# Boundaries between sub-layers reordered, weight slots exchanged, and small sums and differences moved, in a two-layer decoder trunk

**Profile.** How to read it: one execution, slowest core, us unless ns; L and a number is a source line. 1 busy time by engine, 2 the same in 40 slices (tenths; PEclk the granted TensorE clock), 3 DMA queues, 4 the chain that set the end, 5 groups by cost and what they waited for, 6 DMA issues and landing times.

```text
span 3119.3 us, 40607 instructions
## 1 busy us (share of the span) xinstructions
PE 2929.9 (94%) x16999; PEld 2558.1 (82%) x16999; DVE 1541.3 (49%) x2236; ACT 1005.0 (32%) x1455; POOL 193.1 (6%) x188
## 2 busy tenths in 40 slices
PE   6999898989999988999989989899899999899998
PEld 5888897777788788889988879877777887888897
DVE  5555236777344446542255552477753554453323
ACT  3322124444422323222242221354443232332212
POOL 1000001221100020000000000021211002000000
PEclk7999999999999999999999999999999999999999
DMA  6555331222112233542226542222111232343321
GB/s 238 176 189 189 109 96 61 61 62 68 41 55 82 81 127 104 189 135 95 97 88 195 186 167 89 88 62 75 51 52 41 68 95 81 109 122 95 102 89 55
DMA packets 358854, 324.53 MB, mean 104 GB/s; under 512 B 12300, under 2 KB 305552, under 8 KB 357776
## 3 DMA queue, kind: packets, MB, share of 16 engines
q1 hardware_dynamic: 357136, 319.77, 32.4%
q10 hardware_dynamic: 1536, 2.16, 0.2%
HBM read 313.43 MB, written 6.29 MB: 102 GB/s over the span
## 4 chain that ended last, share of the span: by engine, by line
PE 85%; DVE 7%; ACT 3%; issue 2%; POOL 0%; ACTq 0%; DVEq 0%; POOLq 0%
PE PS L769 25%; PE PS L771 24%; PE PS L770 24%; PE PS L973 2%; PE PS L786 2%; DVE WL L1573 1%; PE PS L1048 1%; PE PS L1010 1%; PE PS L1070 1%; PE PS L1034 1%; PE PS L1025 1%; PE PS L1022 1%; PE PS L832 1%; ACT WH L1164 1%; PE PS L779 1%
## 5 line engine op out<-in xcount | busy, mean ns | idle before, releaser
L769 PE MATMUL PS<-HH,WH 128*128 128x512 f32 (+1 forms) x2512 | 974.3, 388 | 27.3 <-DVE WL L1562 10.3
L771 PE MATMUL PS<-HH,WL 128*128 128x512 f32 (+1 forms) x2512 | 948.7, 378 | 0.0
L770 PE MATMUL PS<-HL,WH 128*128 128x512 f32 (+1 forms) x2512 | 946.9, 377 | 0.0
L1562 DVE TENSOR_TENSOR WL<-RAW,WH 128x2048 fp32r<-128x2048 f32 x142 | 325.5, 2292 | 515.5 <-ACT WH L1164 515.5
L769 PEld LDWEIGHTS PS<-HH,WH 128*128 128x128 f32 x2512 | 475.7, 189 | 116.7 <-DVE WL L1573 13.7
L771 PEld LDWEIGHTS PS<-HH,WL 128*128 128x128 f32 x2512 | 475.0, 189 | 88.7
L770 PEld LDWEIGHTS PS<-HL,WH 128*128 128x128 f32 x2512 | 476.1, 190 | 82.0 <-issue 2.9
L1164 ACT ACTIVATE WH<-RAW 128x2048 fp32r<-128x2048 f32 x142 | 271.8, 1914 | 792.6 <-PE PS L771 792.6
L769 PE MATMUL PS<-GH,WH 128*128 128x256 f32 x1408 | 405.0, 288 | 18.2 <-DVE WL L1562 17.5
L771 PE MATMUL PS<-GH,WL 128*128 128x256 f32 x1408 | 403.7, 287 | 0.0
L770 PE MATMUL PS<-GL,WH 128*128 128x256 f32 x1408 | 403.3, 286 | 0.0
(11 more groups left out here) (225 smaller groups left out, 3470.3 us busy)
## 6 DMA issues: line engine op xcount, KB each, us to landing
RAW<-in_ffn_w_in SPq DMA_DIRECT2D x176, 512.0 KB, 5.2
RAW<-in_w_in SPq DMA_DIRECT2D x132, 512.0 KB, 4.7
AW<-in_w_ada SPq DMA_DIRECT2D x248, 256.0 KB, 4.8
RAW<-in_ffn_w_out SPq DMA_DIRECT2D x88, 512.0 KB, 4.2
AWB<-in_w_ada SPq DMA_DIRECT2D x5, 2048.0 KB, 16.0
RAW<-in_w_out SPq DMA_DIRECT2D x16, 512.0 KB, 4.0
x_kept<-X SPq DMA_DIRECT2D x2, 2048.0 KB, 7.4
X<-x_kept SPq DMA_DIRECT2D x2, 2048.0 KB, 10.1
```

What stands on the lines that cost most here:

```text
L769: pe.matmul(o, ah, bh, start=start, stop=skip, skip_group_check=skip)
L770: pe.matmul(o, ah, bl, start=False, stop=skip, skip_group_check=skip)
L771: return pe.matmul(o, al, bh, start=False, stop=stop or skip, skip_group_check=skip)
L1562: dve.tensor_tensor(wl[:, 0:n], RAW[g % 2][:, 0:n], wh[:, 0:n].bitcast(F32), ALU.subtract).then_inc(w_low, 1)
```

**Old kernel.**

| | before |
|---|---|
| time, median of 3 | 3118.58 us |
| the profiled execution's own time | 3121.1 us |
| its span | 3119.3 us |
| TensorE busy | 2929.9 us (94%) |
| VectorE busy | 1541.3 us (49%) |
| ScalarE busy | 1005.0 us (32%) |
| GpSimd busy | 193.1 us (6%) |
| mean granted TensorE clock | 0.975 |
| mean DMA rate | 104 GB/s |

**Computes.**

```python
def modulated_sublayer(x, fn, g_pre, g_post, m, res_w):
    shift, scale, gate = m[:, 0][:, None], m[:, 1][:, None], m[:, 2][:, None]
    h = rms_norm(x, g_pre) * (1.0 + scale) + shift
    return x + res_w * gate * rms_norm(fn(h), g_post)
...
    for l in range(DEPTH):
        mod = (c_act @ w_ada[l] + b_ada[l]).reshape(bsz, 3, 3, D_MODEL)
        x = modulated_sublayer(x, lambda h: swiglu_ffn(h, ffn1_w_in[l], ffn1_w_out[l]),
                               norm_g[l, 0], norm_g[l, 1], mod[:, 0], 0.5)
        x = modulated_sublayer(x, lambda h: token_mixing(h, w_in[l], ...),
                               norm_g[l, 2], norm_g[l, 3], mod[:, 1], 1.0)
        x = modulated_sublayer(x, lambda h: swiglu_ffn(h, ffn2_w_in[l], ffn2_w_out[l]),
                               norm_g[l, 4], norm_g[l, 5], mod[:, 2], 0.5)
```

**Modification.**

1. Slots. `free` and `halves_of` now go by the distance `d` from a boundary's first new group. The last-but-one group of a row product (d = -2) goes to an extra slot WX (0), the last one (d = -1) to the ordinary slot that group -4 leaves, where before it took that of group -3. The first two groups of the next sub-layer take an ordinary slot (0) and WX (1), where before they took both WX.
2. Boundary. ScalarE squares x earlier and takes the second half's post root after two input tiles; TensorE takes the second half's sums of x at k = 3 to 5 of `first_pair`, where before at 4 to 7. The first group of a row product goes through its columns in another order and waits for its banks in four steps, in `w_out` too.
3. Conditioning. `ada` waits for the copy of the chunk before the last one; the eleventh chunk of an FFN 1 is summed at the start of item 3 of the mixer loop, in another bank.
4. Mixer loop. Tiles 0 to 7 of the projections have a bank each (before: 0 to 3). Turned tiles are turned one step later. VectorE takes tiles before it prepares a head, `a_diff` (the level differences) moves from GpSimd to VectorE, each a level ahead, and the first merge weights' low part is made earlier.

```diff
-    def beside(g):
-        return g % NG in (G_MIX, G_MIX + 1, G_FFN2, G_FFN2 + 1) or (g % NG < 2 and now[0] + g // NG > 0)
+    def from_stage(g):
+        g += NG * (now[0] > 0)
+        return min((g - e - n * NG for n in range(3) for e in ROW_ENDS if g - e - n * NG >= -2), default=99)
 
     def free(g):
-        if beside(g):
-            back = max((e for e in ROW_ENDS if e <= g), default=0) - 3
-        else:
-            back = g - (4 if beside(g - 2) else 2)
+        d = from_stage(g)
+        back = g - {-1: 3, 0: 3, 1: 4, 2: 3, 3: 3}.get(d, 2)
...
     def halves_of(g):
-        return (WXH[g % 2], WXL[g % 2]) if beside(g) else (WH[g % 2], WL[g % 2])
+        d = from_stage(g)
+        if d in (-2, 1):
+            return WXH[d > 0], WXL[d > 0]
+        slot = (g + (d in (-1, 0))) % 2
+        return WH[slot], WL[slot]
...
     def bank(tile):
-        return tile if tile < 4 else tile % 2
+        return tile if tile < 8 else tile % 2
+
+    def ada_bank(f, i):
+        return 2 if (f, i) == (0, FI // 2 - 1) else 4 + i % 2
...
-                            if not half and p and (u, i) == (1, 1) and k >= KT // 2:
-                                x_sum(p, 1, k - KT // 2)
+                            if not half and p and (u, i) == (1, 1) and 3 <= k <= 5:
+                                x_sum(p, 1, k - 3)
+                                if k == 5:
+                                    x_sum(p, 1, 3)
...
-                    def ada(i):
-                        pe.wait_ge(ada_part, at(ada_part, i * KT + (ADA_BEFORE[f] + 2) * KT))
-                        pe.wait_ge(ada_out, at(ada_out, ADA_BEFORE[f] + i))
...
-                    if n == FI // 2:
-                        ada(FI // 2 - 1)
...
+                def ada(f, i):
+                    pe.wait_ge(ada_part, at(ada_part, i * KT + (ADA_BEFORE[f] + 2) * KT))
+                    pe.wait_ge(ada_out, at(ada_out, max(ADA_BEFORE[f] + i - 1, 0)))
...
-                        for half in (1, 0) if i == 0 else (0, 1):
-                            for j in range(KT):
-                                if i == 0 and bank_free:
+                        for half, j0 in ((1, 4), (0, 0), (0, 4), (1, 0)) if i == 0 else ((0, 0), (0, 4), (1, 0), (1, 4)):
+                            for j in range(j0, j0 + 4):
+                                if i == 0 and j == j0:
                                     bank_free(half, j)
...
                         if half and j == 0:
-                            pe.wait_ge(ada_out, at(ada_out, ADA_BEFORE[f] + chunks(l, f)))
+                            pe.wait_ge(ada_out, at(ada_out, ADA_BEFORE[f] + chunks(l, f) - (chunks(l, f) == FI // 2)))
...
-                    if k == 1 and m and TILE0[m] - 1 in TURN_OF:
+                    if k == 2 and TILE0[m] - 1 in TURN_OF:
                         turn_values(TILE0[m] - 1)
...
+                def merged_free(half, j):
+                    pe.wait_ge(br_mul, at(br_mul, {(1, 4): KT - 2, (0, 0): KT - 1}.get((half, j), KT)))
...
+                            if (m, k) == (3, 0):
+                                pe.wait_ge(*taken(2))
+                                ada(0, ADA_CHUNKS[0] - 1)
...
-                        if q in (1, 2) and not last:
-                            square_x(b + 1, 0, 2 * q - 2)
-                            square_x(b + 1, 0, 2 * q - 1)
-                    root_y(b, 1)
+                        if q < 2 and not last:
+                            square_x(b + 1, 0, 2 * q)
+                            square_x(b + 1, 0, 2 * q + 1)
...
                     for j in range(KT):
                         input_high(b + 1, 0, j)
+                        if j == 1:
+                            root_y(b, 1)
...
 (VectorE's a_head; a_diff itself is as it was on GpSimd, with dve for pool)
+                    if k == 0:
+                        a_diff(h, 0)
+                    if k + 1 < A_LEVELS:
+                        a_diff(h, k + 1)
...
-                    if (m, k) in PREPARE_AT:
-                        a_prepare(*PREPARE_AT[(m, k)])
                     if MIX[m][0] in TOKEN_KINDS:
                         if k in (2, 4, 6):
                             take(m, k // 2 - 1)
                     elif k == 4 and TILE0[m + 1] - TILE0[m] == 2:
                         take(m, 0)
+                    if (m, k) in PREPARE_AT:
+                        a_prepare(*PREPARE_AT[(m, k)])
...
+                            if (m, k) == (NM - 1, 3):
+                                low(G_BR)
```

More of the change, by code:

```diff
@@ L378, in body @@
     ada_part, ada_sum, ada_out, ada_cols = (
-        sig("ada_part", 19 * KT), sig("ada_sum", 18), sig("ada_out", 18), sig("ada_cols", 9))
+        sig("ada_part", 19 * KT), sig("ada_sum", 18), sig("ada_out", 18), sig("ada_cols", 10))
     y_done, y_copied, y_sq, y_pair = (sig(n) for n in ("y_done", "y_copied", "y_sq", "y_pair"))
@@ L714, in ffn @@
                     if f == 0:
-                        sp.wait_ge(ada_out, at(ada_out, ADA_CHUNKS[0]))
+                        sp.wait_ge(ada_part, at(ada_part, KT * (ADA_CHUNKS[0] + 1)))
+                        sp.wait_ge(ada_out, at(ada_out, ADA_CHUNKS[0] - 1))
                         c = 2 * P
@@ L842, in ffn_in, with rows_product @@
                             if u and i <= n:
-                                ada(i - 1)
-                    if n == FI // 2:
-                        ada(FI // 2 - 1)
-                def rows_product(g0, n, rh, rl, ready, b, bank_free=None):
+                                ada(f, i - 1)
+                def ada(f, i):
+                    pe.wait_ge(ada_part, at(ada_part, i * KT + (ADA_BEFORE[f] + 2) * KT))
+                    pe.wait_ge(ada_out, at(ada_out, max(ADA_BEFORE[f] + i - 1, 0)))
+                    for q in range(4):
+                        mm = pe.matmul(PS[:, ada_bank(f, i), q:q + 1], AACC[i % 2][:, q * P:(q + 1) * P], ones[:, 0:1],
+                                       start=True, stop=True)
+                    mm.then_inc(ada_sum, 1)
+                def rows_product(g0, n, rh, rl, ready, b, bank_free):
                     def column(i, j, half):
-                        wh = WH[(g0 + i) % 2][:, :].rearrange("p (k c) -> p k c", k=2)
-                        wl = WL[(g0 + i) % 2][:, :].rearrange("p (k c) -> p k c", k=2)
+                        wh, wl = (w[:, :].rearrange("p (k c) -> p k c", k=2) for w in halves_of(g0 + i))
                         cols = HALVES[half]
@@ L901, in bank_free @@
                     def bank_free(half, j):
+                        if (half, j) == (1, 4):
+                            pe.wait_ge(x_done, at(x_done, 8 * b))
                         if half and j == 0:
-                            pe.wait_ge(ada_out, at(ada_out, ADA_BEFORE[f] + chunks(l, f)))
+                            pe.wait_ge(ada_out, at(ada_out, ADA_BEFORE[f] + chunks(l, f) - (chunks(l, f) == FI // 2)))
                         if not half and j in (0, 4):
@@ L936, in project @@
                     tile = TILE0[m] + i
-                    if k0 == 0:
+                    if k0 == 0 and tile >= 8:
                         pe.wait_ge(tile_out[tile % 2], at(tile_out[tile % 2], tile // 2))
@@ L1128, in merge @@
                             mm.then_inc((br_done, w_used)[u], 1)
+                def merged_free(half, j):
+                    pe.wait_ge(br_mul, at(br_mul, {(1, 4): KT - 2, (0, 0): KT - 1}.get((half, j), KT)))
                 def merged(i):
-                    if i == 0:
-                        pe.wait_ge(br_mul, at(br_mul, KT))
                     pe.wait_ge(m_low, at(m_low, 2 * i + 2))
@@ L1148, in _ @@
                     merge()
-                    rows_product(G_WO, 4, lambda k: HH[:, k, :], lambda k: HL[:, k, :], merged, 3 * l + 1)
+                    rows_product(G_WO, 4, lambda k: HH[:, k, :], lambda k: HL[:, k, :], merged, 3 * l + 1, merged_free)
                     ffn_in(3 * l + 2, 1, G_FFN2)
@@ L1587, in ffn_in @@
                                 ada_columns(f, i - 2)
+                            if (i, u) == (FI // 2 - 1, 1) and n == FI // 2:
+                                ada_columns(f, i - 1)
                             if i < n:
                                 ada_pieces(f, i, u)
-                    for i in range(min(n, FI // 2 - 2), n):
-                        ada_columns(f, i)
                 def ffn_tile(f, g0, i, u):
@@ L1619, in ada_columns @@
                     ch = i + ADA_FIRST if f == 0 else i + ADA_ALL - ADA_OWN if i < ADA_OWN else i - ADA_OWN
-                    dve.tensor_copy(MOD[:, 4 * ch:4 * ch + 4], PS[:, 4, 0:4]).then_inc(ada_out, 1)
+                    dve.tensor_copy(MOD[:, 4 * ch:4 * ch + 4], PS[:, ada_bank(f, i), 0:4]).then_inc(ada_out, 1)
                 def take(m, i):
@@ L1698, in a_prepare @@
                         dve.tensor_scalar(W1[:, 0, :], W2[:, 1, :], OML[:, h:h + 1], LBC[:, h:h + 1], ALU.mult, ALU.add).then_inc(p_f, 1)
+                    if k == 4:
```

(36 more changed lines are left out.)

**Estimate beforehand.** TensorE, busy for 94% of the span, sets the time, so its idle time and the low clock after it count. Gains of 26 + 20 + 15 + 16 + 4 = 81 us give 3038 us, 8 times in 10 between 3012 and 3072.

**Outcome.**

| | before | after |
|---|---|---|
| time, median of 4 | 3120.92 us (3118.45 to 3125.54) | 2997.82 us (2990.77 to 3001.69) |
| the profiled execution's own time, its span | 3121.1, 3119.3 us | 2997.91, 2996.1 us |
| TensorE busy | 2929.9 us | 2899.3 us |
| TensorE idle (span less busy) | 189.4 us | 96.8 us |
| mean granted TensorE clock | 0.975 | 0.987 |

A forecast was written before the change was run, and what follows sets the result against it.

The forecast's parts named there:

- the 4 us for the mixer loop: Mixer loop: differences leave GpSimd but load VectorE, which delivers AS (TensorE waits 18.8 us); with free banks, earlier takes, 4 us gained.
- the half for the boundary's chains: Boundaries: sums of x (16.0 us) and input's low parts (23.4 us) come earlier; chains through three engines, so half, 20 us.
- the 16 us for the clock: Boundary and chunk stretches: less low clock, 2 us back for each boundary and each chunk, 16 us in all.
- The last group's split will no longer hold TensorE up, 26 us at six boundaries: End of each row product: exchanged slots let the split run a group earlier, removing 4.4 us waits, 26 of 34.2 us.
- The chunk sum's wait, 15 us: Conditioning: the chunk sum's wait of 7.6 us per layer moves into the mixer loop, where its data are ready, 15 us.
- The way to the other side: Mixer levels: VectorE delivers late, TensorE stands some 2 us more in each of 84 levels, 168 us, 3205 us; slower 0.03.

**Why the prediction had the side right and the size wrong.**

The main cause of the gain is that TensorE, which sets the time, stood still and then ran at a low clock at known places, and four separate edits closed most of them: its idle time fell from 189.4 to 96.8 us, and its busy time by 30.6 us for the same matmuls, as the mean granted clock rose from 0.975 to 0.987. Put back one at a time, the weight slots cost 32.5 us, the boundary's order 36.2 us, the mixer loop with the merge 30.6 us and the conditioning sums 19.4 us, together 118.7 of the 123.1 us. The step that failed most is the 4 us for the mixer loop; the half for the boundary's chains and the 16 us for the clock were too small as well.

- "The last group's split will no longer hold TensorE up, 26 us at six boundaries": right. With the slots of before put back, the wait of 4.4 us was there at each of the six ends again, TensorE was 25.8 us more idle, and the kernel took 3030.35 us in place of 2997.82.
- "The chunk sum's wait, 15 us": right. With the old sums the wait was 15.2 us and the kernel lost 19.4 us.
- "The sums of x and the input's low parts hang on chains through three engines, so half, 20 us": too small. These waits fell from 39.4 to 14.1 us, by 25.3 us, and with the boundary's old order the kernel lost 36.2 us, 27.7 of them idle. The chain was not the limit: the 12 us for the squares inside the boundaries came from the order of ScalarE's queue, since squares of x whose operands were ready stood behind squares of y that were not. With ScalarE's order alone put back, those 12 us came back (9.2 us in the time). In the kernel before, a tile of x is ready at 463.45 us, but ScalarE stands 2.25 us for a square of y and squares x only from 465.64:

```profile
462.76 0.69 DVE L1498 TENSOR_TENSOR X<-X,Z 128x512 f32<-128x512 f32 x1
...
465.15 0.60 ACT L1198 ACTIVATE YSQ<-PS 128x512 f32<-128x512 f32 x1 [2.25 <-PE PS L771]
465.64 1.14 ACT L1206 ACTIVATE XSQ<-X 128x512 f32<-128x512 f32 x2
```

  The second-half wait of 2.6 us per boundary went with the earlier sums of x: with both orders put back the waits for the input's low parts were 25.8 us, with ScalarE's alone 12.9. Halving because a chain is long was a guess; walking the queue in the timeline would have given the number.
- "The mixer loop gains 4 us": this step failed most. Putting it back cost 30.6 us, 25.2 of them idle. Two things were missed. One, the sum took only the wait for AS and left out the rest that stands in the same list of TensorE's waits before: tiles of the projections that VectorE took late (AV, BV, VT: 17.4 us before, 4.5 after) and the merge up to the output product, where 14.4 us had stood (6.4 for the merge weights' low part WL, 1.4 for the gated sums MA, and 6.6 under "issue", for which the profile shows no releaser) and 3.1 us were left.

```profile
PE PS L769 <- DVE BV L1643: 6.6, 2, 3.3
PE PS L769 <- issue: 6.6, 2, 3.3
...
PE PS L769 <- DVE AV L1637: 5.6, 2, 2.8
...
PE PS L957 <- DVE VT L1634: 5.2, 6, 0.9
...
PE PS L769 <- DVE MA L1939: 1.4, 2, 0.7
```

  Two, it held that the differences "load VectorE". VectorE's busy time did not rise, 1541.3 to 1539.0 us with 84 subtractions of 0.68 us more, since GpSimd's differences had stretched its other operations. With the differences alone back on GpSimd, QL took 640 ns on average where it takes 415 in the changed kernel, KL 519 where it takes 416, and the kernel lost 11.9 us. One QL beside a running GpSimd difference took 1.26 us where it takes 0.41 us alone. The Trainium skill, "SBUF — State Buffer", section "Who interferes with whom", says that a VectorE operation with two SBUF inputs contends with a GpSimd operation that reads SBUF, and calls the ports that they share an exclusive lock. This trace agrees: that QL began 0.23 us after the difference and ended 0.27 us after it. How much of the 11.9 us is this stretching and how much that each difference now comes a level ahead was not separated.
- "16 us back from the clock": too small, TensorE's busy time fell by 30.6 us. It counted 2 us at each boundary and chunk, but the six waits of 4.4 us alone, put back, made TensorE about 14 us busier behind them, and in the kernel before low stretches stood behind the merge's and the mixer loop's gaps as well (0.50 over the 6 us from 1073 us and over the 6 us from 523 us).
- The way to the other side, that VectorE would be 2 us late in every level, did not come about: the wait for AS fell from 18.8 to 11.5 us, while that for QL rose only from 2.4 to 6.4.

In terms of the sum, 65 us of idle time were forecast and 92.6 measured, and 16 us of clock against 30.6: the two misses make the 42 us. By parts, the mixer loop's 30.6 us in place of 4 is the largest piece of it. What each clock stretch follows is not settled: which of the gaps make the clock fall was only seen, not tried.

**What to carry to other kernels.**

On an engine that is busy for nine tenths of the span, list all its waits before putting a sum together: here the gains of four edits added up, and the largest miss was rows of the list that were left out. Where an instruction waits in its engine's queue though its own operands are ready, the order of the queue is the cause, as with the squares of x; look in the timeline for what the queue stood on before discounting such a wait. Moving work from GpSimd to VectorE need not add to VectorE's busy time, as here, if GpSimd was stretching VectorE's operations: compare the mean time of those operations with and without.

**What was not expected of the hardware.**

The granted clock fell behind gaps that were short. With the old slots it fell about each of the six gaps of 4.4 us (0.50 to 0.61 over the 4 us right behind them), and at 0.50, the lower of its two levels (1.2 of 2.4 GHz), only 21 matmuls ran in 4 us where 36 run at full clock. In the changed kernel it fell behind a wait of 2.0 us in three of five boundaries (0.91 over the 20 us about it). In the kernel with ScalarE's old order, which had the same waits of 2.0 us and 15.6 us more idle time in all, it fell in none. Behind a wait of 1.7 us in layer 1's mixer loop the changed kernel ran for 10 us at 0.50, 29 matmuls where the kernel with the old slots ran 57 at full clock behind the same wait.

The kernel with ScalarE's old order had a mean clock of 0.992 against 0.987, and its TensorE was busy for 6.4 us less. This is not chance in one execution: its four had 0.991 to 0.992, the four of the changed kernel 0.985 to 0.990, which range from 3001.69 to 2990.77 us. So a wait more can cost less than its length; why the clock stays up behind one gap and falls behind an equal one stays open.
